# Retention weights summed over token tiles on GpSimd in a fused retention, convolution and expert layer

## Chip, cores and metric

The kernel runs on all 8 cores of one Trainium2 chip. Each core computes 128 of the 1,024 latent tokens; the cores do not exchange data. The metric is device time in microseconds (us) of the slowest core. Float32 is used throughout; where the kernel says float32r, a float32 value is split in a high and a low part that TensorE multiplies in its faster float32 mode.

## The reference

One layer for 1,024 latent tokens with 256 context tokens ahead of them, width 1,024. Both are normalised and modulated (`h * (1 + scale) + shift`, with one pair of rows for the latent tokens, another for the context). Then come two branches on the same input, merged by gates, and behind them an expert layer:

```python
y = y_f + flip(y_b)                     # retention in both directions, 4 heads
branch_a = (rms(y) * silu(g_ret)) @ w_ret_o
u = depthwise_conv(glu_a * sigmoid(glu_b))          # 31 taps
branch_b = silu(layer_norm(u)) @ w_conv_o
merged = sigmoid(gate_a) * branch_a + sigmoid(gate_b) * branch_b
lat = lat + g1 * rms(merged @ w_out)
lat = lat + g2 * rms(peer(modulate(rms(lat))))      # 8 heads x 16 experts a token
```

The kernel writes retention as attention without softmax: for each head a matrix of weights (decay times score) of 1,280 tokens by the core's 128 tokens. The weighted sum of the modulated tokens is split: the tokens times their scale go through products with the weights, and the shift is the same row for all tokens of a side, so it is multiplied by the *sum of the weights* over that side's tokens. It is this sum that the change is about: one for the 8 latent tiles of 128 tokens, one for the 2 context tiles, each with 4 heads x 128 columns.

## The kernel before, in words

The program has four stages with a barrier of all engines between them: `normalise`, `attend` (keys, scores and the weights, head by head), `mix` (from 274.57 us to about 440 us), and `peer` (experts, which are fetched row by row by GpSimd's indirect transfers). The change touches `mix` alone.

The work of `mix` is a list of 24 units of 1 MB, `MIX_ORDER`: g0 to g3, ga0 to ga3, gb0 to gb3 (three gates; each unit is four products of 128x512), then x4 (the context tokens) and x0 to x3 (the latent ones), then v, conv, ret and out. Each engine has its own loop over this list and does its share of each unit, so the order on an engine is written out by hand, and semaphores tie the engines together.

SP (`block.sync`) loads the units one after the other in list order. A load waits until the unit that held its buffer has been read, and whatever stands behind it in the queue waits as well. There are five buffers at first. `WEIGHTS_DONE`, the unit ga2, is the first that is loaded into the memory of `weights` itself, as two more buffers: from the moment that its high and low copies exist (`w_low`), the weights are not needed as such. ga2 and ga3 go there, later x0 and x1.

ScalarE makes the high copy of the weights at the start, VectorE the low one (`mx_w_lo`, line 1196). Then VectorE does the convolution of the last pair of channel groups, 62 small instructions (lines 526 and 530; `TAPS` says behind which unit: 12 taps at g0, 19 at ga0), and, between these two parts, what belongs to the sums: `keep_w_sums` copies them from PSUM (line 1122), ScalarE multiplies the latent sum by the eight pieces of its shift (line 1061), `add_shifts` adds the context's (line 1129). Behind the gates VectorE splits x4 and x0 (line 205), and `conv_sums` reduces the convolution over channels (line 1170), on which TensorE's product in `channel_sums` waits (line 1298) within the unit x4.

TensorE sums the weights over the 128 tokens of a tile, and over the tiles, in `sum_weights`: a product with a matrix of ones for each tile, for the high and for the low part, 20 in all, behind unit g2.

GpSimd has nothing to do in `mix`.

In the rows, `mx_bank` is PSUM, `own` the core's own tokens, `st_raw` the buffers of the stream, `lat` the tile `lat1`, `mx_rows` the tile `z_t`. A float32 product of 128x512 stands in the trace as two records of PE.

Of the kernel before, what the change touches and what calls it, by code (L numbers as in the profile page):

```python
# [19 lines left out]
F32R = mybir.dt.float32r  # L20
# [3 lines left out]
P = 128  # L24
# [4 lines left out]
LT = SEQ // P  # L29
TILES = (SEQ + CTX) // P  # L30
HALF = 512
EPS = 1e-6
HEADS = 4
# [885 lines left out]
def mix(nc, a, stream, ident, ones, own, branch, cols, weights, mods, late_rows, lat1, h2, h2_t, keys, keys_loaded):  # L919
# [13 lines left out]
    SUM_BANKS = 2  # L933
# [5 lines left out]
    with ExitStack() as ctx:  # L939
        p = Pool(nc, ctx)  # L940
# [6 lines left out]
        slot_of = {"yg": 0, "merged": 1}  # L947
        y, silu_g, gate_a = (p.sb("mx_" + n, [P, D])[:] for n in ("y", "silu_g", "gate_a"))
        w_sums = [y[:, side * HALF:(side + 1) * HALF] for side in range(2)]
        gate_b = h2[:]  # L950
        u_hi, u_lo = (p.sb("mx_u_" + x, [P, KT, P], F32R) for x in ("hi", "lo"))
        padded, _, conv_cols, cv = branch
# [15 lines left out]
        o_scaled, l_scaled = p.sem("mx_o_scaled"), p.sem("mx_l_scaled")  # L968
        convolved = {LAST_PAIR: p.sem("mx_convolved")}
        w_high, w_low, w_summed, w_sums_kept = (p.sem("mx_" + s) for s in ("w_high", "w_low", "w_summed", "w_sums_kept"))  # L970
        own_shift, both_shifts, past_summed, past_kept, z_summed, z_kept = (
            p.sem("mx_" + s) for s in ("own_shift", "both_shifts", "past_summed", "past_kept", "z_summed", "z_kept"))
        turned, t_high, t_low = p.sem("mx_turned"), p.sem("mx_t_high"), p.sem("mx_t_low")
# [32 lines left out]
        def weights_of(w, h):  # L1006
            return w[:].rearrange("p (t h n) -> p t h n", t=TILES, h=HEADS)[:, :, h, :]

        @block.sync
        def _(sp):  # L1010
            eight = "(v p j) -> p v j"
            for n in range(base + stream.RAWS, LAST + stream.RAWS + 2 * stream.MORE + 1):
                if n == unit[WEIGHTS_DONE]:

                    sp.wait_ge(w_low, HEADS)
                stream.load(sp, n)
                if n == unit["x", 3]:
                    sp.dma_start(late[:], mods.rearrange("b n -> (b n)").rearrange(eight, v=4, p=P)).then_inc(late_loaded, 16)
                    sp.dma_start(late_bias[:], a["b_mod"][2 * D:6 * D].rearrange(eight, v=4, p=P)).then_inc(late_loaded, 16)
                    sp.dma_start(late_gain[:], a["gain"][1:4, :].rearrange("v n -> (v n)").rearrange(eight, v=3, p=P)).then_inc(late_loaded, 16)  # L1020
                if n == unit["conv", 0]:
                    sp.wait_ge(late_final, 1)
                    sp.dma_start(late_rows.rearrange("v n -> (v n)").rearrange(eight, v=4, p=P), late[:]).then_inc(late_stored, 16)
                if n == unit["v", 2]:
                    sp.dma_start(lat1[:], a["x_own"]).then_inc(x_loaded, 16)
                    sp.dma_start(keys[:], a["keys"]).then_inc(keys_loaded, 16)
                if n == unit["ret", 2]:
                    sp.wait_ge(late_stored, 16)

                    stream.wait_read(sp, unit["v", 3])  # L1030
                    for i in range(3):
                        sp.dma_start(rows[i], late_rows[i:i + 1, :].to_broadcast([P, D])).then_inc(late_rows_loaded, 16)

        @block.scalar
        def _(act):
            s = nc.scalar

            def turned_high(name, half):
                t = turn_no[name]

                hi = h2_t[:] if name == "h2" else t_hi[slot_of[name]]
                act.wait_ge(turned, 2 * t + half + 1)
                s.activation(hi[:, 4 * half:4 * half + 4, :].rearrange("p k n -> p (k n)"), t_bank[half][:], ACT.Copy).then_inc(t_high, 1)

            def gate(name, half, out, func):
                stream.wait_used(act, unit[name, 2 * half + 1])
                read(s.activation(out[:, half * HALF:(half + 1) * HALF], bank_of(f"{name}{half}")[:], func), f"{name}{half}")

            for h in range(HEADS):
                s.activation(weights_of(w_hi, h), weights[:, h, :, :], ACT.Copy).then_inc(w_high, 1)  # L1050
            for n, (name, i) in enumerate(MIX_ORDER):
                n += base
                if (name, i) == ("out", 0):
                    turned_high("merged", 1)
                stream.split_high(act, n + 2)
                if name in ("g", "ga", "gb") and i % 2:
                    gate(name, i // 2, {"g": silu_g, "ga": gate_a, "gb": gate_b}[name], ACT.Silu if name == "g" else ACT.Sigmoid)
                if (name, i) == ("g", 3):
                    act.wait_ge(w_sums_kept, 2)
                    for k in range(KT):  # L1060
                        s.activation(z_t[:, k, :], w_sums[0], ACT.Copy, scale=shift(k, 0)).then_inc(own_shift, 1)
                if (name, i) == ("gb", 3):

                    act.wait_ge(centred, 1)
                    s.activation(conv_squares, cv[:], ACT.Square).then_inc(squared, 1)
                if (name, i) == ("x", 4):
                    c_root.on_scalar(act)
                if (name, i) == ("x", 0):

                    for k in range(KT):  # L1070
                        act.wait_ge(scaled, k + 1)
                        s.activation(cv[:, k, :], cv[:, k, :], ACT.Silu, bias=conv_cols[:, 2, k:k + 1], scale=conv_cols[:, 1, k:k + 1]).then_inc(silued, 1)
                if (name, i) == ("x", 1):
                    act.wait_ge(silued, KT)
                    s.activation(u_hi[:], cv[:], ACT.Copy).then_inc(u_high, 1)
                if name == "v":
                    stream.wait_read(act, n)
                    at = slice(i * DK, (i + 1) * DK)
                    out = bank_of(f"v{i}")[:, 0:DK]
                    s.activation(y[:, at], out, ACT.Copy).then_inc(y_kept, 1)  # L1080

                    read(s.activation(merged[:, at], out, ACT.Square, accum_out=y_sums[:, i:i + 1]), f"v{i}")
                if (name, i) == ("conv", 0):
                    y_root.on_scalar(act)
                if (name, i) == ("conv", 2):
                    turned_high("yg", 0)
                    turned_high("yg", 1)
                if (name, i) == ("ret", 2):
                    turned_high("merged", 0)
                if (name, i) == ("out", 2):  # L1090

                    s.activation(warm[:], c_root.mean[:, 0:1], ACT.Sqrt)
                if name == "out" and i % 2:
                    half = slice(i // 2 * HALF, (i // 2 + 1) * HALF)
                    stream.wait_used(act, n)
                    s.activation(spare[:, half], bank_of(f"out{i // 2}")[:], ACT.Square, accum_out=o_sums[:, i // 2:i // 2 + 1]).then_inc(o_squared, 1)
            o_root.on_scalar(act)
            for half in range(2):
                at = slice(half * HALF, (half + 1) * HALF)
                act.wait_ge(l_ready, half + 1)  # L1100
                s.activation(spare[:, at], lat1[:, at], ACT.Square, accum_out=l_sums[:, half:half + 1]).then_inc(l_squared, 1)
            l_root.on_scalar(act)
            turned_high("h2", 0)
            turned_high("h2", 1)

        @block.vector
        def _(dve):
# [90 lines left out]
            for n, (name, i) in enumerate(MIX_ORDER):  # L1198
# [10 lines left out]
                for w in range(taps_done, taps_done + TAPS.get((name, i), 0)):  # L1209
                    convolve(nc, dve, branch, convolved, LAST_PAIR, w)  # L1210
                taps_done += TAPS.get((name, i), 0)
                if (name, i) == ("g", 2):
                    keep_w_sums()
                if (name, i) == ("g", 3):
                    add_shifts()
                if (name, i) == ("gb", 3):
                    conv_sums()
# [59 lines left out]
        def _(pe):  # L1277
# [30 lines left out]

            def sum_weights():

                pe.wait_ge(w_low, HEADS)
                for side, (first, count) in enumerate(((0, LT), (LT, TILES - LT))):
                    for t in range(first, first + count):
                        for part, w in enumerate((w_hi, w_lo)):
                            mm = nc.tensor.matmul(bank[SUM_BANKS + side][:], ones.bitcast(F32R), w[:, t * HEADS * P:(t + 1) * HEADS * P],
                                                  start=(t == first and part == 0), stop=(t == first + count - 1 and part == 1))
                    mm.then_inc(w_summed, 1)

            def product(n, c, t, k, start, stop):
                x_hi, x_lo = (x[:, 0, k * P:(k + 1) * P] for x in stream.parts(n, c, 1))  # L1320
# [46 lines left out]
            for n, (name, i) in enumerate(MIX_ORDER):  # L1367
# [7 lines left out]
                else:  # L1375
# [4 lines left out]
                    else:  # L1380
# [5 lines left out]
                        if name == "out" and i < 2:  # L1386
                            pe.wait_ge(t_low, 3 + i)
                        project_unit(nc, pe, stream, n, bank_of(f"{name}{i // 2}")[:], x_hi, x_lo, slice(0, P), i % 2)
                if (name, i) == ("g", 2):
                    sum_weights()  # L1390
                if (name, i) == ("conv", 2):
                    pe.wait_ge(y_gated, HEADS)
# [467 lines left out]
```

## Time and profile before

| what | us |
|---|---|
| three runs, median (lowest to highest) | 874.85 (873.91 to 915.2) |
| the profiled execution | 874.23 |
| its span on the slowest core, core 0 | 872.4 |
| spans of the other cores | 864.6 to 871.9 |

The span runs from the first to the last instruction of a core; the execution's time has 1.8 us around it. Times within the trace count from the start of the span. Each of the 8 cores has a trace of its own; rows without a core are of core 0. The idle time in square brackets in a timeline is that of the engine just ahead of the row, with what ended it.

### The profile page before, as it was taken

What the parts mean: (1) busy time and instruction counts of PE and PEld (TensorE: products, weight loads), DVE (VectorE), ACT (ScalarE), POOL (GpSimd) and SP (SyncE); (2) the same over time, 40 slices, a digit from 0 to 9 for tenths busy, and PEclk for the clock granted to TensorE, in tenths of its full rate; (3) what the DMA queues carried; (4) which work ended last, traced back from release to release, by engine and by line L of the source; (5) the groups of instructions that cost most, each with busy time, mean ns of one, the idle gap of its engine ahead of it and who ended that gap; (6) DMA issues with size and microseconds to landing.
All of it is one profiled execution on the core that took longest, in us unless ns stands there. A gap on an engine that the chain in (4) does not pass through costs nothing. (4 is left out here: it accounts for less than half of the span.)

```text
span 872.4 us, 8129 instructions; the slowest of 8 cores (864.6 to 872.4 us)
## 1 busy us (share of the span) xinstructions
PE 701.1 (80%) x2640; PEld 425.6 (49%) x2640; DVE 549.1 (63%) x1410; ACT 210.5 (24%) x453; POOL 190.2 (22%) x179
## 2 busy tenths in 40 slices
PE   3597999999999999999985879775766657676664
PEld 0335888787876558887673444321222222222221
DVE  0626329989897766148756685756748585664444
ACT  2633412313123334136422121200101010100001
POOL 0000310424241000000004424333333323233310
PEclk9698999999999999999998989999999999899998
DMA  7656674737375996349958999999999999999993
GB/s 240 242 199 247 215 222 164 248 129 254 117 257 181 332 335 232 97 147 294 335 186 263 340 345 344 321 340 342 346 330 337 340 340 334 340 346 338 333 339 123
DMA packets 37178, 235.88 MB, mean 270 GB/s; under 512 B 6536, under 2 KB 6920, under 8 KB 10128
## 3 DMA queue, kind: packets, MB, share of 16 engines
q0 software_dynamic: 18432, 134.23, 45.2%
q1 hardware_dynamic: 17536, 95.87, 33.0%
q10 hardware_dynamic: 1168, 5.26, 1.8%
q8 instruction: 21, 0.34, 0.2%
q14 instruction: 21, 0.17, 0.1%
HBM read 234.79 MB, written 0.56 MB: 270 GB/s over the span
## 5 line engine op out<-in xcount | busy, mean ns | idle before, releaser
L1716 PE MATMUL pr_acc<-pr_row,pr_diagonal 128*128 128x512 f32 x512 | 263.2, 649 | 122.2 <-DVE pr_diagonal L1643 122.0
L1633 DVE SCALAR_TENSOR_TENSOR pr_row<-pr_row,h 128x1024 f32<-128x1024 f32 x128 | 156.7, 1224 | 136.5 <-DMA pr_row<-in_experts,pr_expert 136.2
L1716 PEld LDWEIGHTS pr_acc<-pr_row,pr_diagonal 128*128 128x128 f32 x512 | 94.6, 201 | 284.6 <-DVE pr_diagonal L1643 206.7
L1534 POOL DMA_INDIRECT pr_row<-in_experts,pr_expert x126 | 132.3, 1050 | 246.6 <-PE pr_acc L1716 236.7
L1505 ACT ACTIVATE pr_acts<-pr_dots 128x1 f32<-128x1 f32 x128 | 25.8, 202 | 312.3 <-DVE pr_row L1633 312.2
L530 DVE SCALAR_TENSOR_TENSOR conv<-padded,taps,conv 128x128 f32<-128x128 f32 x240 | 64.0, 345 | 0.2
L775 DVE SCALAR_TENSOR_TENSOR at_total<-st_raw,c_silu,at_total 128x512 f32<-128x512 f32 x56 | 49.6, 886 | 3.7 <-DMA st_raw<-in_w_mod_late 1.7
L256 PE MATMUL at_k_bank<-h_hi,st_hi 128*128 128x512 f32 x128 | 51.4, 401 | 0.4 <-DVE at_tmp L745 0.4
L257 PE MATMUL at_k_bank<-h_lo,st_hi 128*128 128x512 f32 x128 | 50.9, 397 | 0.0
L258 PE MATMUL at_k_bank<-h_hi,st_lo 128*128 128x512 f32 x128 | 50.3, 393 | 0.0
L696 POOL TENSOR_TENSOR at_keys<-at_keys,at_tmp 128x512 f32<-128x512 f32 x8 | 17.4, 2180 | 142.0 <-DVE at_tmp L745 142.0
L1643 DVE TENSOR_SCALAR pr_diagonal<-ident,pr_acts,pr_gates 128x128 f32<-128x128 f32 x128 | 44.2, 345 | 6.1 <-ACT pr_acts L1505 5.4
L1534 POOL DMA_INDIRECT pr_row<-in_experts,pr_lead x2 | 2.1, 1028 | 185.3 <-DVE pr_lead L1564 185.3
L430 PE MATMUL n_row_bank<-st_raw,c_silu 128*2 128x512 f32 x64 | 30.7, 634 | 9.8 <-DMA st_raw<-in_w_mod 9.8
L875 PEld LDWEIGHTS at_k_bank<-own,st_raw 128*128 128x128 f32 x256 | 35.0, 190 | 6.3 <-issue 6.3
L875 PE MATMUL at_k_bank<-own,st_raw 128*128 128x160 f32 x256 | 36.8, 302 | 1.2 <-PE at_k_bank L258 1.2
L1306 PE MATMUL mx_bank<-st_raw,own 128*128 128x512 f32 x80 | 34.9, 593 | 1.8 <-PEq L60 1.8
L832 PE MATMUL at_k_bank<-h_ctx,st_raw 128*128 128x257 f32 x128 | 31.6, 407 | 4.2 <-PEq L60 4.2
L256 PE MATMUL mx_bank<-mx_w_hi,st_hi 128*128 128x512 f32 x80 | 32.1, 401 | 0.0
L258 PE MATMUL mx_bank<-mx_w_hi,st_lo 128*128 128x512 f32 x80 | 31.4, 392 | 0.0
L832 PEld LDWEIGHTS at_k_bank<-h_ctx,st_raw 128*128 128x128 f32 x128 | 25.8, 205 | 11.0 <-issue 5.1
L257 PE MATMUL mx_bank<-mx_w_lo,st_hi 128*128 128x512 f32 x80 | 31.1, 388 | 0.0
(265 smaller groups left out, 975.9 us busy)
## 6 DMA issues: line engine op xcount, KB each, us to landing
st_raw<-in_w_mod_late SPq DMA_DIRECT2D x16, 1024.0 KB, 6.8
st_raw<-in_w_mod SPq DMA_DIRECT2D x8, 1024.0 KB, 8.8
st_raw<-in_w_glu SPq DMA_DIRECT2D x8, 1024.0 KB, 5.7
st_raw<-in_w_query SPq DMA_DIRECT2D x6, 1024.0 KB, 12.5
n_x<-in_tokens SPq DMA_DIRECT2D x10, 512.0 KB, 18.5
st_raw<-in_w_k SPq DMA_DIRECT2D x4, 1024.0 KB, 5.7
st_raw<-in_w_q SPq DMA_DIRECT2D x4, 1024.0 KB, 9.8
st_raw<-in_w_g SPq DMA_DIRECT2D x4, 1024.0 KB, 5.5
```

The source lines that it names most:

```text
L256: nc.tensor.matmul(out, s_hi, m_hi, start=start, stop=False)
L257: nc.tensor.matmul(out, s_hi, m_lo, start=False, stop=False)
L258: return nc.tensor.matmul(out, s_lo, m_hi, start=False, stop=stop)
L530: add = v.scalar_tensor_tensor(out=cv[:, j, :], in0=taken, scalar=taps[:, j, w:w + 1], in1=cv[:, j, :], op0=ALU.mult, op1=ALU.add)
L775: add = v.scalar_tensor_tensor(out=total[:], in0=w[:, j, :], scalar=c, in1=total[:], op0=ALU.mult, op1=ALU.add)
L832: mm = nc.tensor.matmul(pair[j][:, 0:CTX + 1], w[:, k, j * P:(j + 1) * P], h_ctx[:, k, :], start=(k == 0), stop=(k == KT - 1))
L875: mm = nc.tensor.matmul(pair[part][:, 0:WIN], w[:, k, part * P:(part + 1) * P], own[:, k, :], start=(k == 0), stop=(k == KT - 1))
L1306: mm = nc.tensor.matmul(bank_of(f"{name}{i // 2}")[:], own[:, k, OWN], w[:, j, :], start=(k == 0), stop=(k == KT - 1))
L1534: nc.gpsimd.indirect_dma_start(rows[n % RING], None, a["experts"], bass.IndirectOffsetOnAxis(ap=ids, axis=0)).then_inc(gathered[n % RING], 16)
L1633: v.scalar_tensor_tensor(out=u, in0=u, scalar=1.0, in1=h2[:], op0=ALU.mult, op1=ALU.mult, accum_out=dots[:, slot:slot + 1]).then_inc(dotte ...
L1643: v.tensor_scalar(diagonal[n % DIAGONALS][:], ident, acts[:, slot:slot + 1], gates[:, slot:slot + 1], ALU.mult, ALU.mult).then_inc(weighte ...
L1716: nc.tensor.matmul(acc[half][:], diagonal[n % DIAGONALS][:], row[:, D + half * HALF:D + (half + 1) * HALF], start=(n == 0), stop=(n == SLO ...
```

## The change

GpSimd, in a block of its own, adds the two context tiles of the weights, then the eight latent ones, in float32 and in SBUF, into the two halves of `lat1`, which is free at that time: 1 + 7 adds of 128x512, each waiting for the one before. TensorE then needs one float32 product with the ones for each side. The copy of the sums and the shifts move two units back (g2 to ga0, g3 to ga1). SP waits for the totals ahead of the first load into `weights`, and for the sums ahead of the load into `lat1`.

```diff
+        w_totals = [lat1[:, side * HALF:(side + 1) * HALF] for side in range(2)]
...
+        @block.gpsimd
+        def _(pool):
+            tiles = weights[:].rearrange("p h t n -> p t h n")
+            chain = Chain(pool, w_totalled)
+            for side, (first, count) in enumerate(((LT, TILES - LT), (0, LT))):
+                total = w_totals[1 - side].rearrange("p (h n) -> p h n", h=HEADS)
+                chain.step(nc.gpsimd.tensor_tensor(total, tiles[:, first], tiles[:, first + 1], ALU.add))
+                for t in range(first + 2, first + count):
+                    chain.step(nc.gpsimd.tensor_tensor(total, total, tiles[:, t], ALU.add))
...
                 if n == unit[WEIGHTS_DONE]:
 
                     sp.wait_ge(w_low, HEADS)
+                    sp.wait_ge(w_totalled, TILES - 2)
...
                 if n == unit["v", 2]:
+                    sp.wait_ge(w_summed, 2)
                     sp.dma_start(lat1[:], a["x_own"]).then_inc(x_loaded, 16)
...
-                if (name, i) == ("g", 3):
+                if (name, i) == ("ga", 1):
                     act.wait_ge(w_sums_kept, 2)
...
-                if (name, i) == ("g", 2):
+                if (name, i) == ("ga", 0):
                     keep_w_sums()
-                if (name, i) == ("g", 3):
+                if (name, i) == ("ga", 1):
                     add_shifts()
...
-                pe.wait_ge(w_low, HEADS)
-                for side, (first, count) in enumerate(((0, LT), (LT, TILES - LT))):
-                    for t in range(first, first + count):
-                        for part, w in enumerate((w_hi, w_lo)):
-                            mm = nc.tensor.matmul(bank[SUM_BANKS + side][:], ones.bitcast(F32R), w[:, t * HEADS * P:(t + 1) * HEADS * P],
-                                                  start=(t == first and part == 0), stop=(t == first + count - 1 and part == 1))
-                    mm.then_inc(w_summed, 1)
+                pe.wait_ge(w_totalled, TILES - 2)
+                for side in range(2):
+                    nc.tensor.matmul(bank[SUM_BANKS + side][:], ones, w_totals[side], start=True, stop=True).then_inc(w_summed, 1)
...
-                if (name, i) == ("g", 2):
+                if (name, i) == ("ga", 0):
                     sum_weights()
```

On VectorE, from the start of `mix` to the splits of x4 and x0, these instructions stand in a row in the kernel before:

```order
L1196 TENSOR_TENSOR mx_w_lo<-weights,mx_w_hi 128x10x128 x4
L526 TENSOR_SCALAR conv<-padded,taps,conv_cols 128x128 x2
L530 SCALAR_TENSOR_TENSOR conv<-padded,taps,conv 128x128 x22
L1122 COPY mx_y<-mx_bank 128x512 x2
L1129 SCALAR_TENSOR_TENSOR mx_rows<-mx_y,cols,mx_rows 128x512 x8
L530 SCALAR_TENSOR_TENSOR conv<-padded,taps,conv 128x128 x38
L205 SCALAR_TENSOR_TENSOR st_lo<-st_raw,rstd,st_hi 128x1024 x2
```

And this is the same place of the changed kernel, whose line numbers are 14 higher there:

```order
L1210 TENSOR_TENSOR mx_w_lo<-weights,mx_w_hi 128x10x128 x4
L526 TENSOR_SCALAR conv<-padded,taps,conv_cols 128x128 x2
L530 SCALAR_TENSOR_TENSOR conv<-padded,taps,conv 128x128 x60
L1136 COPY mx_y<-mx_bank 128x512 x2
L1143 SCALAR_TENSOR_TENSOR mx_rows<-mx_y,cols,mx_rows 128x512 x8
L205 SCALAR_TENSOR_TENSOR st_lo<-st_raw,rstd,st_hi 128x1024 x2
```

The copy of the sums and the shifts stood between the two parts of the convolution, and now stand behind both: 66 instructions follow each other without one that waits for the sums.

On SP, around the first load into `weights`, with the semaphores that each row waits for (`n_low` stands for `w_low`, `n_chained` for the new `w_totalled`), the difference is:

```order
 L169 DMA st_raw<-in_w_gate_a 128x2048
 L169 DMA st_raw<-in_w_gate_a 128x2048 [waits st_pe_read]
-L169 DMA weights<-in_w_gate_a 128x2048 [waits n_low]
+L169 DMA weights<-in_w_gate_a 128x2048 [waits n_chained,n_low]
 L169 DMA weights<-in_w_gate_a 128x2048
 L169 DMA st_raw<-in_w_gate_b 128x2048 [waits st_pe_read] x4
```

The load keeps its place in the queue and gets a second wait; all other loads of the stage stand behind it as before.

## Rows read from the trace of the kernel before

**Rows 1.** The page's head, and a group of its section of DMA issues.

```profile
span 872.4 us, 8129 instructions; the slowest of 8 cores (864.6 to 872.4 us)
...
st_raw<-in_w_glu SPq DMA_DIRECT2D x8, 1024.0 KB, 5.7
```

**Rows 2.** Timeline of PE, 270 to 325 us: start, duration, instruction, idle time before.

```profile
274.59 10.54 PE L1306 MATMUL mx_bank<-st_raw,own 128*128 128x512 f32 x24 [1.84 <-PEq L60]
284.57 0.80 PE L1315 MATMUL mx_bank<-mx_w_hi,ones 128*128 128x512 f32 x1
...
289.57 10.46 PE L1306 MATMUL mx_bank<-st_raw,own 128*128 128x512 f32 x24
299.87 7.03 PE L1306 MATMUL mx_bank<-weights,own 128*128 128x512 f32 x16
...
322.37 0.46 PE L1298 MATMUL mx_bank<-mx_y,ones 128*128 128x128 f32 x2 [0.35 <-DVE mx_y L1170]
```

**Rows 3.** Timeline of POOL, the last instructions of the stage before.

```profile
267.39 1.27 POOL L696 TENSOR_TENSOR at_keys<-at_keys,at_tmp 128x512 f32<-128x512 f32 x1 [10.21 <-DVE at_tmp L745]
...
269.85 0.52 POOL L690 TENSOR_TENSOR at_glu_b<-at_glu_b,at_edge 128x160 f32<-128x160 f32 x1
270.44 0.54 POOL L691 TENSOR_TENSOR padded<-at_glu_a,at_glu_b 128x160 f32<-128x160 f32 x1
```

**Rows 4.** Timeline of DVE, 275 to 325 us.

```profile
275.87 5.70 DVE L1196 TENSOR_TENSOR mx_w_lo<-weights,mx_w_hi 128x1280 fp32r<-128x1280 f32 x4 [2.20 <-ACT mx_w_hi L1050]
281.49 0.59 DVE L526 TENSOR_SCALAR conv<-padded,taps,conv_cols 128x128 f32<-128x128 f32 x2
282.01 5.87 DVE L530 SCALAR_TENSOR_TENSOR conv<-padded,taps,conv 128x128 f32<-128x128 f32 x22
...
299.82 10.06 DVE L530 SCALAR_TENSOR_TENSOR conv<-padded,taps,conv 128x128 f32<-128x128 f32 x38
...
317.87 2.47 DVE L205 SCALAR_TENSOR_TENSOR st_lo<-weights,rstd,st_hi 128x1024 fp32r<-128x1024 f32 x2
320.26 1.96 DVE L1170 TENSOR_REDUCE mx_y<-conv 128x128 f32<-128x1024 f32 x1
```

**Rows 5.** Timelines of DVE and of POOL on core 7, 149 to 154 us.

```profile
149.27 4.29 DVE L530 SCALAR_TENSOR_TENSOR conv<-padded,taps,conv 128x128 f32<-128x128 f32 x16
...
151.44 2.71 POOL L679 TENSOR_TENSOR at_decay<-at_decay,at_back 128x256 f32<-128x256 f32 x1 [21.06 <-ACT at_back L610]
```

**Rows 6.** Timelines of POOL and of DVE, three places from 132 to 181 us.

```profile
132.48 0.78 POOL L690 TENSOR_TENSOR at_glu_b<-at_glu_b,at_edge 128x160 f32<-128x160 f32 x1 [9.66 <-ACT at_glu_a L626]
...
162.55 1.74 POOL L697 TENSOR_TENSOR at_keys<-at_keys,at_tmp 128x512 f32<-128x512 f32 x1
163.17 1.67 DVE L775 SCALAR_TENSOR_TENSOR at_total<-st_raw,c_silu,at_total 128x512 f32<-128x512 f32 x1
...
176.24 3.24 DVE L205 SCALAR_TENSOR_TENSOR st_lo<-st_raw,cols,st_hi 128x256 fp32r<-128x256 f32 x8
176.40 4.21 POOL L696 TENSOR_TENSOR at_keys<-at_keys,at_tmp 128x512 f32<-128x512 f32 x1 [10.22 <-DVE at_tmp L745]
```

**Rows 7.** Timeline of SP's queue, when the loads are issued.

```profile
274.55 0.33 SPq L169 DMA_DIRECT2D st_raw<-in_w_g  x1
...
281.60 0.98 SPq L169 DMA_DIRECT2D weights<-in_w_gate_a  x2
...
303.49 3.76 SPq L169 DMA_DIRECT2D weights<-in_token_pairs  x2
```

**Rows 8.** DMA, issued at 274.55, 303.49 and 313.8 us: size, us to landing.

```profile
st_raw<-in_w_g SPq DMA_DIRECT2D x1, 1024.0 KB, 7.0
...
weights<-in_token_pairs SPq DMA_DIRECT2D x1, 1024.0 KB, 10.5
...
st_raw<-in_token_pairs SPq DMA_DIRECT2D x1, 1024.0 KB, 7.9
```

**Rows 9.** Timeline of PE, behind its longest wait in the stage.

```profile
401.00 1.09 PE L1290 MATMUL mx_bank<-ident,mx_y 128*128 128x128 f32 x8 [2.12 <-DVE mx_y L1159]
```

**Rows 10.** Windows, 402 to 406 us: busy us by engine, granted clock, DMA.

```profile
402.00:406.00 4.00, 4.00 (x12) 3.15 (x12) 3.40 (x5) 1.84 (x3) 0.00 (x0) 0.57 0.94 305
```

More of the change, by code:

```diff
@@ L970, in mix @@
         w_high, w_low, w_summed, w_sums_kept = (p.sem("mx_" + s) for s in ("w_high", "w_low", "w_summed", "w_sums_kept"))
+        w_totalled = p.sem("mx_w_totalled")
         own_shift, both_shifts, past_summed, past_kept, z_summed, z_kept = (
```

## The prediction

> **What bounds the kernel now.** I read four views in this order: the page's head, TensorE's timeline around the changed products, the other engines' timelines in the same stretch, and the GpSimd timeline of the stage before, the only place where GpSimd adds such tiles.
>
> The span is 872.4 us [rows 1]; the last half is a stream of expert rows that the change leaves alone. The change sits in the mixing stage. From 274.59 to 322.37 TensorE has no idle time: 12 gate products, the 20 summing products from 284.57, and 28 more gate products from 289.57, the pair of units that lies in the old weights from 299.87 [rows 2]. The first idle time is 0.35 us at 322.37, for a sum that VectorE makes. So here TensorE sets the pace, and what it saves is saved at the end too, unless something else becomes late. The transfers are nearly as tight: the load issued at 274.55 landed 7.0 us later (281.55), the one issued at 303.49 10.5 us later (314.0), and that is the tenth load of 1 MB behind the first, so they come at 3.25 us each [rows 7, 8]; a gate unit on TensorE takes four products of 0.86 us (10.29 us from 289.57 to 299.87, over 12), 3.43 us. The transfers only just keep up.
>
> **What is removed.** Twenty products took 284.57 to 289.57, 5.00 us. Two float32 products of the gates' shape at 0.86 us take their place: 1.7 us. TensorE does 3.3 us less. If that were all, the kernel would take 870.9.
>
> **What is added: eight adds on GpSimd.** A float32 add of 128x512 in SBUF took 1.27 us while VectorE was idle, and a step that waits for the one before started 0.07 us behind its end (269.85 + 0.52, then 270.44) [rows 3]. So 1.34 us per step, 10.7 us for eight, from 274.6 to 285.3 if nothing is in the way. The new operand has four runs of 128 columns with a stride, which no row shows; I take the same price, with the 1.74 us of a hindered add as upper bound (+2.8 us for seven) and none below.
>
> Something is in the way. VectorE makes w_lo from 275.87 in four instructions (5.70 us), then 2 and 22 instructions of the convolution up to 287.88 [rows 4]. All but the two first of the convolution read two operands in SBUF. What GpSimd does beside such a run, the stage before shows. On core 7 an add of 128x256 was issued at 151.44 in a run of 16 convolution instructions that ended at 153.56: it took 2.71 us, where one of twice the size takes 1.27, and ended at 154.15 [rows 5]. On core 0 an add of 128x512 issued at 176.40 beside eight back-to-back instructions (to 179.48) took 4.21 us and ended 1.13 us behind them [rows 6]. With waits between VectorE's instructions the two take turns: 1.74 us for the add, 1.67 us for VectorE's [rows 6].
>
> The Trainium skill, "SBUF — State Buffer", section "SBUF: two separate sides", has a rule for this: a GpSimd instruction and a VectorE instruction with two SBUF inputs exclude each other, whichever starts first, for the whole instruction. That the two exclude each other the trace bears out. By the rule's letter the lock would change hands at each VectorE instruction, which is rival A below; on core 7 it stayed with VectorE through some nine instructions.
>
> I take the rows: a run without gaps keeps GpSimd out. And the change makes that run longer. The 38 convolution instructions that stood behind the shifts (299.82) now follow the 22 directly, since the copy of the sums and the shifts moved behind them. The run is 275.87 to 281.5, 2 instructions to 282.0, and 60 instructions at (10.06 - 0.35)/37 = 0.262 us: the last starts at 282.01 + 59 x 0.262 = 297.5 and ends at 297.8. GpSimd gets its first add in (274.6 to 275.9, while VectorE waits for the first copy), the second ends 1.13 us behind the run at 299.0, and six more take 8.0: **the totals are ready at T = 307.0**. Should an add slip in between w_lo and the convolution, VectorE ends about 1.3 us later and one add less is left, so T stays.
>
> **Who waits for T.** TensorE: it reaches the sum at 274.6 + 16 x 0.86 = 288.4, with ga0 291.8, and stands for 15 us. The sums (to about 309) and seven gate units (24.0) end near 333 to 335, against 320.0 before.
>
> SP: before, it waited for w_lo only and issued the first load into the old weights at 281.60 [rows 7]. Now it waits for T, and all later loads stand behind it in its queue: ga2, ga3, four of gb, x4 and x0 are eight loads, and once ga1 has landed nothing moves. The 1 MB loads of the stage before landed 5.7 us after issue by their median [rows 1], my figure for a free queue; seven more at 3.25 make 22.7, so x0 lands at T + 28.4 = 335.4. From there VectorE's queue decides: the split of x0 (ScalarE's first half, taken like one of VectorE's at 1.2, then VectorE's two, 2.47) is queued ahead of the reduction over channels (1.96, at 320.26 before) [rows 4], and TensorE's channel sum comes 0.15 behind it. That is 5.7 us: the sum starts at T + 34.1 = 341.1, against 322.37 [rows 2]. **The delay is 18.7 us**, the 3.3 us saved included. TensorE itself is there earlier: x4 lands one load before x0 (332.1), is split by 335.8, and its first three products and their three partners take 1.5, so TensorE waits from 337.3, some 3.8 us. All that follows depends on this sum, and no later load is tight (the one of x3 landed at 321.7 [rows 8], when the first past products had just begun), so nothing makes it up.
>
> TensorE's clock: behind an idle time of 2.12 us the granted clock was 0.57 for 4.0 us, the lower level (1.2 GHz) for most of it, which costs 0.43 x 4.0 = 1.7 us [rows 9, 10]; behind one of 1.84 us, at 274.59, the products ran at their usual pace [rows 2]. The new wait is longer than either: I add 1.7, with 0 and 3.4 as bounds. The same loss behind the first wait is hidden by the loads.
>
> The three other edits cost nothing. The copy of the sums and the shifts took from 289.57 to 299.82 [rows 2, 4]; now they start at 309 and end near 320, under the gate units and well before the past products at 336. The load of x_own, which now waits for the sums, is issued behind the units of v, when they are long done. The 38 convolution instructions come earlier, and nobody waits for them before the reduction.
>
> **Sum:** 874.2 (the profiled run; the median of the three is 874.85) + 18.7 + 1.7 = **894.6 us**, 2.3% more. A measurement of this kernel can tell about 2% from no change, so 892.4 is the bound, 18 us above.
>
> **Rivals.** In general the delay is T + 34.1 - 322.4, never below -3.3; it is nothing at T = 288.3 and 2% at 306 (304.5 with the clock's share).
>
> A: the lock changes hands at each instruction. GpSimd adds between the four w_lo instructions (1.41 each) and then between short ones (0.3): five adds by 286.7, three more by 291.6. Delay +3.3: 877.5. For it: an add of 128x160 issued at 132.48 on core 0, beside such a run, took only 0.78 us [rows 6]. Against it: the other two, held to the end of the run [rows 5, 6].
>
> B, the other side: GpSimd is not hindered at all, or goes first. T = 285.3, the load of ga2 is 3.7 us later than before, and TensorE keeps its 3.3 us: 870.9, no slower than before. For it: GpSimd's first add is there first, and its operands are in other tiles. It turns into a loss when T passes 288.3. Against it: every hindered row.
>
> C: as forecast, but the pent-up loads flow faster. The load issued at 313.8 landed at 321.7, so the three behind 314.0 came at 2.57 us each [rows 8]. Then x0 lands 4.7 us earlier, the delay is 14.0 and the gate units set it as much: 888.3, or 890 with the clock.
>
> **How the numbers follow.** Case of a held lock: 0.84. In it the ends are 886 (C, no loss of clock, a little faster start) and 900 (first load at 7.0, adds at 1.74, a clock loss of 3.4, not all at once); 0.60 lies above 892.4 and 0.24 below. A has 0.11 and B 0.05. So slower 0.60, same 0.39 and faster 0.01, since no case reaches 857. The range 886 to 900 leaves out A, B and little of the first.
>
> **What would show it.** In the changed profile: one add of about 1.3 us and a second of over 20 us on GpSimd; VectorE with 60 convolution instructions in a row, unstretched; the summing products at about 307 with 15 us of idle time ahead of them, released by GpSimd; SP's wait ahead of the first load into the old weights; the channel sum at about 341, behind VectorE. It is wrong if the eight adds alternate with VectorE's instructions (T near 290), if the second load chain ends before 330, or if TensorE waits for nothing at the channel sum.

## The result and the profile after

The changed kernel takes 878.59 us (median of five runs, 877.87 to 878.78), against 874.85 before: a ratio of 1.0043, with an interval of 1.0027 to 1.0059. It is slower by 0.4%, where 2.3% was forecast. Some executions, such as the one of 915.2 us before, are slower by some per cent whatever the kernel; the ratios leave them out. The time is close to rival A (877.5), and its mechanism is mostly rival A's as well.

The head of the page, the answer to the first of [rows 1]:

```profile
span 876.1 us, 8107 instructions; the slowest of 8 cores (865.3 to 876.1 us)
```

The view of the cores, three of its rows:

```profile
core 0: 871.8 us, clock 0.960
...
core 3: 865.3 us, clock 0.962
...
core 5: 876.1 us, clock 0.954
```

Averaged over the eight cores the spans are 2.7 us longer than before (870.9 against 868.15); the time is that of the slowest core, and it grew by 3.7. Rows without a core are again of core 0, where the stage starts at 274.34 (274.59 before).

The timeline of POOL, which answers to the forecast's main step:

```profile
274.33 3.92 POOL L1017 TENSOR_TENSOR lat<-weights 128x512 f32<-128x512 f32 x2 [4.07 <-POOLq L60]
278.33 11.49 POOL L1019 TENSOR_TENSOR lat<-lat,weights 128x512 f32<-128x512 f32 x6
```

The eight adds run from 274.33 to 289.82, 1.94 us each. The totals are ready at T = 289.8, not at 307.0, and no add takes 20 us. On all eight cores that is 15.5 us behind the start of the stage.

The timeline of DVE, the answer to [rows 4]:

```profile
275.62 8.93 DVE L1210 TENSOR_TENSOR mx_w_lo<-weights,mx_w_hi 128x1280 fp32r<-128x1280 f32 x4 [2.20 <-ACT mx_w_hi L1064]
284.48 2.62 DVE L526 TENSOR_SCALAR conv<-padded,taps,conv_cols 128x128 f32<-128x128 f32 x2
287.02 17.93 DVE L530 SCALAR_TENSOR_TENSOR conv<-padded,taps,conv 128x128 f32<-128x128 f32 x60
304.86 1.28 DVE L1136 COPY mx_y<-mx_bank 128x512 f32<-128x512 f32 x2
...
317.97 2.48 DVE L205 SCALAR_TENSOR_TENSOR st_lo<-st_raw,rstd,st_hi 128x1024 fp32r<-128x1024 f32 x2 [5.57 <-ACT st_hi L192]
320.69 2.48 DVE L205 SCALAR_TENSOR_TENSOR st_lo<-weights,rstd,st_hi 128x1024 fp32r<-128x1024 f32 x2 [0.25 <-ACT st_hi L192]
323.09 1.87 DVE L1184 TENSOR_REDUCE mx_y<-conv 128x128 f32<-128x1024 f32 x1
```

VectorE paid what GpSimd gained: the four w_lo instructions took 8.93 us (5.70 before), the first two of the convolution 2.62 (0.59). Then 60 convolution instructions stand in one row, as forecast; at an undisturbed 15.8 us their 17.93 hold another 2.1 us of waiting. A closer look at the start of that row shows the turns. DVE first, three single instructions of 287 to 290 us, the first three of the row:

```profile
287.02 0.34 DVE L530 SCALAR_TENSOR_TENSOR conv<-padded,taps,conv 128x128 f32<-128x128 f32 x1
...
287.28 1.35 DVE L530 SCALAR_TENSOR_TENSOR conv<-padded,taps,conv 128x128 f32<-128x128 f32 x1
...
288.55 1.42 DVE L530 SCALAR_TENSOR_TENSOR conv<-padded,taps,conv 128x128 f32<-128x128 f32 x1
```

and POOL, the same stretch, the two last adds:

```profile
287.09 1.39 POOL L1019 TENSOR_TENSOR lat<-lat,weights 128x512 f32<-128x512 f32 x1
...
288.56 1.26 POOL L1019 TENSOR_TENSOR lat<-lat,weights 128x512 f32<-128x512 f32 x1
```

Each add runs at nearly its free price (1.27 us, [rows 3]), and one short instruction of VectorE, free at 0.35, is stretched over it. The add issued at 287.09 got in although VectorE's next instruction had started (287.28) before the one under way ended (287.36); that matters for experiment 3.

The timeline of SP's queue, the answer to [rows 7]:

```profile
274.68 3.69 SPq L169 DMA_DIRECT2D st_raw<-in_w_gate_a  x2
289.89 0.81 SPq L169 DMA_DIRECT2D weights<-in_w_gate_a  x2
...
300.95 4.00 SPq L169 DMA_DIRECT2D weights<-in_token_pairs  x2
```

and of PE, the answer to [rows 2]:

```profile
274.34 17.40 PE L1320 MATMUL mx_bank<-st_raw,own 128*128 128x512 f32 x40 [1.84 <-PEq L60]
291.58 1.88 PE L1327 MATMUL mx_bank<-lat,ones 128*128 128x512 f32 x4
293.30 3.60 PE L1320 MATMUL mx_bank<-st_raw,own 128*128 128x512 f32 x8
297.22 7.37 PE L1320 MATMUL mx_bank<-weights,own 128*128 128x512 f32 x16 [0.32 <-DMA weights<-in_w_gate_a]
...
325.10 0.46 PE L1312 MATMUL mx_bank<-mx_y,ones 128*128 128x128 f32 x2 [2.92 <-DVE mx_y L1184]
```

TensorE does not wait for the totals at all: they come 1.8 us before it wants them. The two products take 1.88 us in place of 5.00. But the load of ga2 leaves at 289.89 instead of 281.60, TensorE waits 0.32 us for it at 297.22, and then 2.92 us at the channel sum, which starts 50.8 us behind the stage's start against 47.8 before. The eight cores have 47.8 to 51.3 (mean 49.8), and before all had 47.8.

### The profile page after: what moved, and what is told of

It reads as the page before. It is cut to its first block and busy times, and to the rows that moved or that the text cites. A ratio compares the mean times of both kernels' runs of the same rounds, so it can differ in the third digit from the quotient of the medians.

```text
span 876.1 us, 8107 instructions; the slowest of 8 cores (865.3 to 876.1 us)
## 1 busy us (share of the span) xinstructions
PE 701.3 (80%) x2624; PEld 423.3 (48%) x2624; DVE 555.1 (63%) x1410; ACT 210.8 (24%) x453; POOL 204.6 (23%) x187
## 5 line engine op out<-in xcount | busy, mean ns | idle before, releaser
L530 DVE SCALAR_TENSOR_TENSOR conv<-padded,taps,conv 128x128 f32<-128x128 f32 x240 | 66.0, 354 | 0.2
L256 PE MATMUL at_k_bank<-h_hi,st_hi 128*128 128x512 f32 x128 | 51.3, 400 | 0.1
L256 PE MATMUL mx_bank<-mx_w_hi,st_hi 128*128 128x512 f32 x80 | 32.3, 403 | 2.5 <-DVE st_lo L205 2.5
L257 PE MATMUL mx_bank<-mx_w_lo,st_hi 128*128 128x512 f32 x80 | 31.6, 395 | 0.0
```

The source lines that it names most:

```text
L256: nc.tensor.matmul(out, s_hi, m_hi, start=start, stop=False)
L257: nc.tensor.matmul(out, s_hi, m_lo, start=False, stop=False)
L530: add = v.scalar_tensor_tensor(out=cv[:, j, :], in0=taken, scalar=taps[:, j, w:w + 1], in1=cv[:, j, :], op0=ALU.mult, op1=ALU.add)
```

## The experiments

The question is double: what lets GpSimd in here, when the rows of before showed it shut out, and what the loss of 3 to 4 us is made of. The main number besides the time is the channel sum's distance from the start of the stage: +47.8 before, +49.8 in the mean after.

**1. The forecast's own case: GpSimd comes into the middle of the run.** One wait is put ahead of the adds, so that the first comes when ten convolution instructions are done.

```diff
         def _(pool):
+            pool.wait_ge(convolved[LAST_PAIR], 10)
             tiles = weights[:].rearrange("p h t n -> p t h n")
```

> The changed kernel, but GpSimd starts its eight adds only when ten convolution instructions of VectorE are done (a wait for convolved >= 10), so it comes in the middle of VectorE's run and not ahead of it. Theory ARRIVAL (GpSimd is kept out to the end of a run that is under way when it comes, and takes turns only because its first add was there first): first add over 13 us long, totals ready at about 34 us from the stage's start, channel sum at about 69, 894 to 897 us in all. Theory OPERANDS (what the instructions read or how long they are decides, whoever comes first): the adds take turns with VectorE at about 1.6 us each, totals ready at about 24 us from the stage's start, 885 to 887 us.

Ratio 1.0261 (1.0243 to 1.0279), 897.16 us. POOL, the first add alone and the six last:

```profile
281.40 14.69 POOL L1018 TENSOR_TENSOR lat<-weights 128x512 f32<-128x512 f32 x1 [14.17 <-DVE conv L530]
...
297.51 7.96 POOL L1020 TENSOR_TENSOR lat<-lat,weights 128x512 f32<-128x512 f32 x6
```

DVE:

```profile
273.01 5.70 DVE L1211 TENSOR_TENSOR mx_w_lo<-weights,mx_w_hi 128x1280 fp32r<-128x1280 f32 x4 [2.19 <-ACT mx_w_hi L1065]
278.62 0.60 DVE L526 TENSOR_SCALAR conv<-padded,taps,conv_cols 128x128 f32<-128x128 f32 x2
279.13 15.84 DVE L530 SCALAR_TENSOR_TENSOR conv<-padded,taps,conv 128x128 f32<-128x128 f32 x60
```

PE:

```profile
305.53 3.39 PE L1328 MATMUL mx_bank<-lat,ones 128*128 128x512 f32 x4 [16.39 <-POOL lat L1020]
...
339.02 0.67 PE L1313 MATMUL mx_bank<-mx_y,ones 128*128 128x128 f32 x2 [3.15 <-DVE mx_y L1185]
```

The lock-out exists. One add of 1.27 us took 14.69 and ended 1.1 us behind the run (296.09 against 294.97), past some 50 of VectorE's instructions, none of which was stretched. T is 33.7 us into the stage on all cores, and what the forecast had behind it came true: TensorE stood 16 us, the channel sum came 66.3 to 69.6 us into the stage (T + 34.1 gives 67.8).

**2. What the loss is made of.** Two kernels go to the load behind SP's new wait. The first is the changed kernel with gb0 in place of ga2 as the first load into the old weights, so that ga2 and ga3 go to other buffers and do not stand behind the new wait; the second is the kernel before with the same edit alone.

```diff
-WEIGHTS_DONE = ("ga", 2)
+WEIGHTS_DONE = ("gb", 0)
```

> The changed kernel with WEIGHTS_DONE at gb0 in place of ga2: the load that waits for the totals is the one of gb0, two units later in the queue, and ga2 and ga3 go into buffers that TensorE has read. GpSimd and VectorE do the same as in the changed kernel. Theory LOADS (the loss is the wait of the loads for the totals, and only that): the channel sum of TensorE is 3 us earlier than in the kernel before, 871 to 872 us, 0.996 of before. Theory CONTENTION (the loss is that VectorE's work is stretched by GpSimd): no gain over the changed kernel, 878 us.

> Control for e2: the kernel before with WEIGHTS_DONE at gb0 in place of ga2. Both theories: within 0.1% of the kernel before, since the transfers still have a buffer whenever they need one. If it is faster by 0.3% or more, the gain of e2 is not the change's.

In the changed kernel: 0.9988 (0.9973 to 1.0003). In the kernel before: 1.0004 (0.9994 to 1.0015), channel sum at +47.8 as ever. PE of the first:

```profile
290.47 1.88 PE L1327 MATMUL mx_bank<-lat,ones 128*128 128x512 f32 x4
292.19 10.46 PE L1320 MATMUL mx_bank<-st_raw,own 128*128 128x512 f32 x24
302.49 7.03 PE L1320 MATMUL mx_bank<-weights,own 128*128 128x512 f32 x16
...
318.94 0.46 PE L1312 MATMUL mx_bank<-mx_y,ones 128*128 128x128 f32 x2 [1.17 <-DVE mx_y L1184]
```

SP of the same:

```profile
288.79 0.80 SPq L169 DMA_DIRECT2D weights<-in_w_gate_b  x2
```

SP's wait is still there (the load of gb0 leaves at 288.79, just behind T at 288.71), but TensorE wants that unit only at 302.49. Its wait for ga2 is gone, and the channel sum comes at +45.7 on all cores, 2.0 us earlier than before and 4 earlier than after. Of the 3.1 us that TensorE saves (5.00 - 1.88), 1.2 is now waited away for VectorE, and the rest shows. GpSimd's adds are the same as in the changed kernel (T = +15.5), so it is the loads that cost.

The time shows less than the channel sum: 874.28 us, not told apart from before, where LOADS expected 871 to 872. Part of the difference may be clock. In the six us behind the next long wait (that of [rows 9]) seven of the eight cores were granted 0.76 to 0.82, where before it was three of eight (0.77 to 0.82); at 0.76 that is about 1.4 us of a core. The rest was not traced.

The third kernel has the load's delay without GpSimd: it is the kernel before, in which SP also waits for the copy of the summed weights.

```diff
                     sp.wait_ge(w_low, HEADS)
+                    sp.wait_ge(w_sums_kept, 1)
```

> The kernel before, with no GpSimd work; only SP waits for the first copied sum (at about 16 us from the stage's start) ahead of the first load into the weights, as late as the totals are in the changed kernel. Theory LOADS: the channel sum is at about 51 us from the stage's start in place of 47.8, behind VectorE, which waits for the load of x0; 878 us, 1.004 of before, though TensorE has all its 20 products. Theory CONTENTION: 875 us, as before.

Ratio 1.0066 (1.0048 to 1.0084). SP and, below it, PE:

```profile
288.79 0.80 SPq L169 DMA_DIRECT2D weights<-in_w_gate_a  x2
```

```profile
322.38 0.46 PE L1299 MATMUL mx_bank<-mx_y,ones 128*128 128x128 f32 x2 [2.10 <-DVE mx_y L1171]
```

The load leaves 15.9 us into the stage (15.6 in the changed kernel), and the channel sums come at +49.5 to +52.0, with waits of 2.1 to 3.3 us for VectorE. No add runs, no instruction of VectorE is stretched, TensorE has its twenty products, and the loss is at least that of the change. So LOADS holds: the delayed loads are enough to explain it. The 5.8 us are more than the channel sum's delay of 1.8 to 4.2, and the clock accounts for the difference in kind: from the channel sum to the products behind the next long wait every core of before takes 78.7 us, and here seven of eight take 80.2 to 81.4, with a granted clock of 0.72 or 0.51 in the six us behind the sum.

The fourth has the three moves and nothing else: the sum behind ga0, its copy and the shifts one unit pair later, in the kernel before.

```diff
-                if (name, i) == ("g", 2):
+                if (name, i) == ("ga", 0):
                     sum_weights()
...
-                if (name, i) == ("g", 2):
+                if (name, i) == ("ga", 0):
                     keep_w_sums()
-                if (name, i) == ("g", 3):
+                if (name, i) == ("ga", 1):
                     add_shifts()
```

> The kernel before with the moves alone: the 20 summing products behind ga0 in place of g2, the copy of the sums and the shifts two units later; nothing on GpSimd. Both theories (LOADS and CONTENTION): within 0.1% of the kernel before, channel sum at about 47.8 us from the stage's start. If it is slower, the moves have a part in the change's loss.

Ratio 1.0003 (0.9993 to 1.0014), channel sum at +47.8. The moves cost nothing, as forecast.

**3. What lets GpSimd in.** Here each kernel is the changed one with a wait or two, run once, and it is the traces that count. First, GpSimd comes while VectorE is within the four long w_lo instructions, and no longer before them:

```diff
         def _(pool):
+            pool.wait_ge(w_low, 1)
```

> The changed kernel, but GpSimd waits for the first of VectorE's four w_lo instructions, so it comes when the second has just started. Theory ARRIVAL (whoever comes into a run that is under way is kept out to its end): one add of over 20 us, totals ready at about 34 us from the stage's start, 895 us. Theory PHASE (only the short convolution instructions, whose successor is there 0.26 us later, keep GpSimd out; between long ones it gets its turn): totals at about 18 us from the stage's start, 881 us.

878.91 us. POOL, the first add alone:

```profile
277.25 2.45 POOL L1018 TENSOR_TENSOR lat<-weights 128x512 f32<-128x512 f32 x1 [6.47 <-DVE mx_w_lo L1211]
```

It got its turn at the next boundary; T moved by 1.6 us to +17.1 and no further. Being there first is not needed, and coming in the midst of a run without gaps does not shut GpSimd out either where the instructions are long: ARRIVAL is false there, and PHASE has the right outcome.

Then a pause: four adds as before, and the fifth waits until the run is ten instructions old.

```diff
                 for t in range(first + 2, first + count):
+                    if t == 4:
+                        pool.wait_ge(convolved[LAST_PAIR], 10)
```

> The changed kernel, but GpSimd pauses behind its fourth add until ten convolution instructions are done, then makes the other four. Theory ENTRY (what counts is the run that GpSimd finds when it comes, not who had the pair before): adds one to four take turns as in the changed kernel, the fifth lasts until VectorE's run of short instructions ends, over 12 us, and the totals are ready at about 31 us from the stage's start, 891 us. Theory HISTORY (an engine that has taken turns goes on doing so): the fifth add takes its turn too, totals at about 21 us, 885 us.

POOL, from 289 us on:

```profile
289.94 14.62 POOL L1021 TENSOR_TENSOR lat<-lat,weights 128x512 f32<-128x512 f32 x1 [4.11 <-DVE conv L530]
```

Four adds with their turns earlier in the stage do not help the fifth: 14.62 us, to the end of the run. ENTRY is right and HISTORY false. T was +31.6 where 31 was expected. The time, 896.47 us, is some 5 us above the expectation. Of these some 3 are in the expectation itself: the forecast's formula gives 874.2 + (31.6 + 34.1 - 47.8) + 1.7 = 893.8 for this T, and the channel sums, +64.5 to +68.2, are where it puts them (65.7). The rest was not followed up.

Next, GpSimd comes at the very start of the convolution, when w_lo is finished:

```diff
         def _(pool):
+            pool.wait_ge(w_low, HEADS)
```

> The changed kernel, but GpSimd waits for all four w_lo instructions, so its first add comes when the first short instruction of the convolution has just begun. Theory ENTRY with LENGTH (between instructions of 0.26 us GpSimd finds no opening unless it holds the pair when the next one starts): one add of over 15 us, totals at about 34 us from the stage's start, 896 us. Theory START (at the beginning of a run of short instructions there is still an opening, only deep in it there is none): the adds take turns, totals at about 19 us, 883 us.

POOL:

```profile
277.49 1.30 POOL L1018 TENSOR_TENSOR lat<-weights 128x512 f32<-128x512 f32 x1 [11.59 <-DVE mx_w_lo L1211]
...
280.34 1.27 POOL L1020 TENSOR_TENSOR lat<-lat,weights 128x512 f32<-128x512 f32 x1
```

DVE:

```profile
277.33 0.34 DVE L526 TENSOR_SCALAR conv<-padded,taps,conv_cols 128x128 f32<-128x128 f32 x1
277.58 1.29 DVE L526 TENSOR_SCALAR conv<-padded,taps,conv_cols 128x128 f32<-128x128 f32 x1
...
280.33 1.42 DVE L530 SCALAR_TENSOR_TENSOR conv<-padded,taps,conv 128x128 f32<-128x128 f32 x1
```

It is in at once and takes turns with every short instruction from there; T = +17.9, 882.2 us. So the short run as such does not shut GpSimd out, and START has the right outcome. What at the start lets it in is not shown: the instruction under way when the first add came was L526 and not one of L530, and the two differ in what they read as well as in their place. The second L526 is stretched too, though it was left out of the forecast's list of those that read two operands in SBUF.

Last, the first experiment again, with a wait in the convolution that leaves a gap between the instructions of this run: each now waits for the end of the one before.

```diff
-            dve.wait_ge(done[pair], 2 * (w - 1) + c + 1)
+            dve.wait_ge(done[pair], 2 * w + c if pair == KT // 2 - 1 else 2 * (w - 1) + c + 1)
```

> e1 (GpSimd comes in the middle of the convolution) with a gap behind each of the last pair's convolution instructions: each waits for the one just before it to end, not for the one before that. If it is the overlap of VectorE's instructions that keeps GpSimd out, the eight adds now take turns with them, the first one under 2 us, and the totals are ready at about 24 us from the stage's start: 886 us. If GpSimd is kept out for another reason, the first add stays over 14 us and the time at 896 us or above.

POOL:

```profile
282.54 2.61 POOL L1018 TENSOR_TENSOR lat<-weights 128x512 f32<-128x512 f32 x2 [14.86 <-DVE conv L530]
285.23 7.97 POOL L1020 TENSOR_TENSOR lat<-lat,weights 128x512 f32<-128x512 f32 x6
```

DVE:

```profile
279.40 31.00 DVE L530 SCALAR_TENSOR_TENSOR conv<-padded,taps,conv 128x128 f32<-128x128 f32 x60
```

GpSimd comes at the same point of the same run and is in at once, eight adds in 10.7 us, which is the free price. So gaps are enough to let it in in the midst of the run, where without them (instructions 0.262 us apart, 0.35 us long) it waits for the end. That the overlap of VectorE's instructions is what keeps it out is not shown: in the changed kernel the add of 287.09 got in between two instructions of the same kind that overlap as much. The run itself now takes 31 us (15.84 in the first experiment). The time, 885.06 us, is no gain: T is +21.3, and the channel sums come at +54.0 to +57.2, where T + 34.1 gives 55.4.

**4. A better version.** The late slots of experiment 2, and the 19 taps moved from ga0 to ga2, so that VectorE has the sums' copy and shifts done first.

```diff
-    TAPS = {("g", 0): 12, ("ga", 0): CONV_W - 12}
+    TAPS = {("g", 0): 12, ("ga", 2): CONV_W - 12}
```

> e2 with the second part of the convolution moved from ga0 to ga2, so that VectorE copies the sums and adds the shifts ahead of it and not behind it. In e2 the channel sum waited 1.17 us for VectorE, whose split of x4 waited for ScalarE, which was late with its gates since its share of the shifts came late. Expected: the channel sum about 0.9 us earlier than in e2, at 44.8 us from the stage's start with some 0.3 us of wait, 872 to 873 us. If the wait stays, it is the loads or the gate units that hold ScalarE.

Ratio 0.9977 (0.9964 to 0.9990), 873.1 us where the kernel before took 875.5 beside it: faster than both kernels, and not told apart from the version of experiment 2. The channel sum did not come earlier as was hoped (+46.0), and DVE shows why:

```profile
300.45 10.06 DVE L530 SCALAR_TENSOR_TENSOR conv<-padded,taps,conv 128x128 f32<-128x128 f32 x38
310.43 4.87 DVE L205 SCALAR_TENSOR_TENSOR st_lo<-st_raw,rstd,st_hi 128x1024 fp32r<-128x1024 f32 x4
315.21 1.89 DVE L1184 TENSOR_REDUCE mx_y<-conv 128x128 f32<-128x1024 f32 x1
```

There is no idle time left ahead of the reduction: with the loads out of the way VectorE sets the channel sum. TensorE's wait for it is 1.5 us, where 0.3 was expected.

## Why the prediction was wrong

- **TensorE's saving: right.** 5.00 us became 1.88, 3.1 saved where 3.3 was forecast.
- **The adds' free price: right.** 1.27 us and 0.07 between them, with the strided operand as well (1.26 in the changed kernel, 1.27 and 1.30 at the start of the convolution); its upper bound of 1.74 was not needed.
- **"A run without gaps keeps GpSimd out ... the second ends 1.13 us behind the run": this step failed.** It was applied from the second add on. The second add was issued at 275.69, next to the first of four long w_lo instructions, and got its turn behind it, as did each one behind that (1.94 us each, VectorE 3.2 + 2.0 + 2.1 us longer). When the short run came, GpSimd was already taking turns, its next add 0.07 us behind the last, and went on doing so. The rows that I had taken as the rule [rows 5, 6] are real: experiments 1 and 9 repeat them at 14.69 and 14.62 us. But they show an add that comes into the middle of a run whose instructions overlap. The add of [rows 6] that took only 0.78 us was the row to ask about, and I gave it 0.11.
- **The rule of the Trainium skill** ("SBUF — State Buffer", "SBUF: two separate sides"), that each side holds the pair for a whole instruction: the changed kernel's trace agrees, with adds of 1.26 and VectorE's instructions stretched to 1.42. Experiments 1 and 9 go against its letter: VectorE kept the pair over some 50 instructions (14.69 and 14.62 us).
- **T + 34.1 for the channel sum: right, and what makes the time.** Measured T + 35.3 on core 0, and T + 32.3 to T + 35.8 over the cores. The first load landed 7.3 us after issue (297.2), where I took 5.7, and the seven behind it came 3.18 apart (3.25 taken). At this T, 15.5 us into the stage, the forecast's own formula gives 1.8 us of delay; 3.0 was measured on core 0, 2.0 in the mean.
- **Who waits: half right.** SP's loads decide, which experiments 2 and 4 show from both sides, and VectorE releases the channel sum. TensorE's stand of 15 us at the summing products is absent, as T came before it.
- **The clock: right in kind.** Behind the longer waits the granted clock falls on some cores. The windows of core 5 behind its waits of 3.22 us at the channel sum and 2.13 us later:

```profile
325.70:329.70 4.00, 3.93 (x12) 3.30 (x13) 1.96 (x3) 1.06 (x1) 0.00 (x0) 0.62 0.84 260
405.70:411.70 6.00, 5.92 (x23) 4.89 (x24) 5.32 (x7) 2.58 (x4) 0.00 (x0) 0.72 0.95 276
```

and of core 3 behind its waits of 2.66 and 2.13 us, with 19 and 30 products in the same time:

```profile
318.80:322.80 4.00, 3.98 (x19) 3.33 (x19) 2.31 (x3) 1.06 (x1) 0.00 (x0) 1.00 0.91 261
397.40:403.40 6.00, 5.92 (x30) 4.95 (x31) 6.00 (x8) 3.74 (x5) 0.00 (x0) 1.00 0.92 300
```

  By the granted clock core 5 loses 0.38 x 4 + 0.28 x 6 = 3.2 us here, core 3 nothing, and they are the slowest core and the fastest. Only the first of the two places is the change's: from the channel sum to the second wait cores 1, 5 and 7 take 81.3, 80.0 and 79.9 us, and the other five, like all eight before, 78.7, while behind the second wait before too had three cores at 0.77 to 0.82 over six us. As an estimate from these, 2.0 us of channel sum and 0.7 of clock in the mean of the cores make the 2.7 by which their spans grew. That the slowest core grew by 3.7 was not taken apart.
- **The moves at nothing: right**, by experiment 5.

Given T, the sum holds. In experiment 1 T was 33.7 us into the stage where the forecast had 32.4; its sum would then be 895.9, and the kernel took 897.16. That rival A's 877.5 lies so near the result is in part luck: it had T 1.5 us too late (17.0 us into the stage) and no loss of clock, and with the measured T its formula gives 876.0. The range was too narrow because the lock's behaviour, the one thing that the trace of before showed in two ways, had 0.84 on one of them.

What stays open: why GpSimd, once it takes turns, keeps them through the short run, where its next add is issued 0.01 us behind VectorE's next instruction (288.56 and 288.55 above) and still goes first; and why the add at 132.48 in [rows 6] got in. The runs show at which points it gets in and at which not, and that gaps between VectorE's instructions are enough; they do not show how the two are chosen between.

## What to carry to other kernels

When work goes to GpSimd beside VectorE, ask when its first instruction comes: ahead of VectorE's run, between long instructions or at the run's start the two took turns (in the changed kernel 1.94 us for each add of 1.27, with VectorE 7.3 us longer over the eight), while in the middle of short instructions that overlap one add waited 14.7 us for the run's end. And look at who waits for the result in a queue with other work behind it: the saving on TensorE was lost to eight loads behind one wait on SP, and moving the wait to a later load brought it back.

## What was not expected of the hardware

- An instruction of VectorE with one tile in SBUF and per-partition scalars (L526, 128x128) is held up by an add of GpSimd too: 1.29 to 1.42 us in place of 0.34.
- Gaps between VectorE's instructions let GpSimd in without delay: eight adds in 10.7 us beside a run of 60, against 24.1 (281.40 to 305.47) in experiment 1, from the same point of the run on.
- The same idle time of TensorE costs some cores clock and others not: behind 2.13 us core 5 was granted 0.72 over 6 us and core 3 1.00.
- Float32 products behind an idle time of 16.39 us took 3.39 us, and 1.88 without it.
